# Output projection: first two row tiles stored, loaded and normalised within attention, norms one tile ahead

**Trace summary.** The page is one execution under the profiler, slowest core; times in us unless marked ns, Lnnn a source line. Parts: engine busy times, 40 slices in busy tenths (PEclk is TensorE's granted clock), DMA queues, the critical chain, the costliest instruction groups (busy, mean ns, idle before and its releaser), DMA issues.

```text
span 2757.1 us, 40503 instructions
## 1 busy us (share of the span) xinstructions
PE 2702.5 (98%) x14774; PEld 2248.6 (82%) x14774; DVE 1553.7 (56%) x2361; ACT 1043.3 (38%) x2069; POOL 1077.5 (39%) x818
## 2 busy tenths in 40 slices
PE   9999999999998999999998999999999999999998
PEld 9888888788887887888886888888888887788876
DVE  3356655577784332333337666668766665654364
ACT  6433333366684223232334333335333332222332
POOL 7644444311011113112126455555554543552252
PEclk9999999999999999999999999999999999999999
DMA  8757868544495333123235233335333327544454
GB/s 283 241 174 259 269 203 276 198 137 147 123 248 191 129 130 138 58 81 92 81 124 174 89 115 115 99 100 195 115 115 100 100 88 244 211 144 141 137 180 131
DMA packets 260105, 425.38 MB, mean 154 GB/s; under 512 B 18256, under 2 KB 157520, under 8 KB 258896
## 3 DMA queue, kind: packets, MB, share of 16 engines
q1 hardware_dynamic: 222512, 355.29, 39.1%
q10 hardware_dynamic: 37408, 67.65, 7.8%
HBM read 282.35 MB, written 135.27 MB: 151 GB/s over the span
## 4 chain that ended last, share of the span: by engine, by line
PE 55%; DVE 2%; DMA 2%; POOL 1%; ACT 1%; issue 1%; SPq 1%; POOLq 0%; ACTq 0%; DVEq 0%
PE gu_acc L51 10%; PE gu_acc L53 10%; PE gu_acc L52 10%; PE down_acc L51 4%; PE down_acc L52 4%; PE down_acc L53 4%; PE cross_sum_o L51 2%; PE cross_sum_s L51 2%; PE cross_sum_s L53 2%; PE cross_sum_o L53 2%; PE cross_sum_o L52 2%; PE cross_sum_s L52 2%; DVE gu_t L2549 0%; PE cross_turned L2227 0%; PE cross_turned L1945 0%
## 5 line engine op out<-in xcount | busy, mean ns | idle before, releaser
L51 PE MATMUL gu_acc<-gu_t,shared_m 128*128 128x512 f32 x704 | 274.8, 390 | 5.7 <-DVE gu_t L2549 5.7
L52 PE MATMUL gu_acc<-gu_t,shared_m 128*128 128x512 f32 x704 | 273.9, 389 | 0.0
L53 PE MATMUL gu_acc<-gu_t,shared_m 128*128 128x512 f32 x704 | 273.9, 389 | 0.0
L350 POOL TENSOR_TENSOR front_wq_lo<-front_wq_raw,front_wq_hi 128x1024 fp32r<-128x1024 f32 x72 | 179.3, 2492 | 200.2 <-ACT front_wq_hi L346 200.0
L2492 ACT ACTIVATE shared_m<-kept_x 128x512 fp32r<-128x512 f32 x175 | 109.3, 628 | 211.0 <-PE gu_acc L53 190.6
L51 PEld LDWEIGHTS gu_acc<-gu_t,shared_m 128*128 128x128 f32 x704 | 132.2, 188 | 36.3 <-issue 5.4
L53 PEld LDWEIGHTS gu_acc<-gu_t,shared_m 128*128 128x128 f32 x704 | 132.2, 188 | 27.5
L52 PEld LDWEIGHTS gu_acc<-gu_t,shared_m 128*128 128x128 f32 x704 | 132.2, 188 | 27.2
L346 ACT ACTIVATE front_wq_hi<-front_wq_raw 128x1024 fp32r<-128x1024 f32 x72 | 76.1, 1057 | 184.7 <-PE qkv_acc L53 95.0
L51 PE MATMUL gu_acc<-shared_m 128*128 128x512 f32 x352 | 138.0, 392 | 2.9 <-POOL shared_m L2465 2.5
L52 PE MATMUL gu_acc<-shared_m 128*128 128x512 f32 x352 | 137.6, 391 | 0.0
(11 more groups left out here) (353 smaller groups left out, 7563.5 us busy)
## 6 DMA issues: line engine op xcount, KB each, us to landing
front_wq_raw<-in_w_in ACTq DMA_DIRECT2D x69, 512.0 KB, 4.1
head_h<-qk_d SPq DMA_DIRECT2D x48, 512.0 KB, 5.4
ahead_w_even<-in_w_gate SPq DMA_DIRECT2D x44, 512.0 KB, 4.5
kept_x<-in_w_up SPq DMA_DIRECT2D x44, 512.0 KB, 4.3
a_d<-gu_a_mix SPq DMA_DIRECT2D x88, 256.0 KB, 3.2
a_d<-gu_a SPq DMA_DIRECT2D x66, 256.0 KB, 4.1
kept_x<-in_w_down SPq DMA_DIRECT2D x56, 256.0 KB, 4.8
shared_m<-a_d SPq DMA_DIRECT2D x19, 704.0 KB, 4.3
```

The costliest lines, as they stand in the source:

```text
L51: pe.matmul(out, l_hi, r_hi, start=first, stop=False)
L52: pe.matmul(out, l_hi, r_lo, start=False, stop=False)
L53: return pe.matmul(out, l_lo, r_hi, start=False, stop=last)
L350: pool.tensor_tensor(self.lo[:, i % Q_SLOTS, :], self.raw[:, i % Q_SLOTS, :], raw(self.hi[:, i % Q_SLOTS, :]), ALU.subtract).then_inc(self ...
```

**Timings so far.**

| quantity | value |
|---|---|
| time, median of 3 | 2760.76 us |
| profiled execution: its time / its span | 2758.91 / 2757.1 us |
| TensorE (PE) busy | 2702.5 us, 98% |
| VectorE (DVE) / ScalarE (ACT) / GpSimd (POOL) busy | 1553.7 / 1043.3 / 1077.5 us |
| PE busy of 909 to 933 us | 24.00 us, clock 1.00 |
| PE busy of 852 to 856 us | 2.02 us, clock 1.00 |
| PE busy of 856 to 858 us | 0.28 us, clock 0.84 |
| clock in 858 to 860 / 860 to 862 us | 0.50 / 0.81 |
| products of the output projection | x768, 389 ns median, first start 861.2 us, last 1052.9 us |

**Task.**

```python
oa = window_sink_gqa(qa, ka, va, sinks[l])            # (1, 2048, 512)
ob = chunk_relbias_attention(qb, kb, vb, rel_bias[l]) # (1, 2048, 512)
mix = jnp.concatenate([rmsnorm(oa, g_grp_a[l]), rmsnorm(ob, g_grp_b[l])], axis=-1)
x = x + mix @ w_out[l]                                # (2048, 1024) @ (1024, 1024)
```

**Modification.** The last column block is stored in three pieces: row tiles 0 and 1, tiles 2 to 7, tiles 8 to 15. The first goes out at step 93, before the second, and the loads of row tiles 0 and 1 wait for it and no longer for the second piece. Both tiles are squared by ScalarE between steps 97 and 98, ahead of the last two copies of the values; GpSimd and VectorE finish both norms in attention. The stage behind waits until both later pieces have landed. Within it each tile's Square, root and scaling stand one tile earlier in the order of their engine, so that VectorE scales tile n+2 before it adds tile n to the residual.

```diff
@@ stage_attention, gpsimd
                 norm.pool_rsqrt(pool, 0, 0)
+                norm.pool_rsqrt(pool, 1, 1)
@@ stage_attention, scalar
                 def store_last(z):
 
-                    act.wait_ge(s_out, NS - (1 - z) * HT // 2)
+                    a, b = ((0, 2), (2, HT), (HT, NT))[z]
+                    act.wait_ge(s_out, NS - (NT - b) // 2)
                     cols = (N_PAIR - 1) * P
-                    act.dma_start(mix_d[z * HALF:(z + 1) * HALF, cols:cols + P].rearrange("(i p) c -> p i c", p=P),
-                                  out[:, 1, z * HT:(z + 1) * HT, :]).then_inc(s_last if z else s_st[1], 16)
+                    act.dma_start(mix_d[a * P:b * P, cols:cols + P].rearrange("(i p) c -> p i c", p=P),
+                                  out[:, 1, a:b, :]).then_inc(s_last if z else s_st[1], 16)
...
                         if step == job_end(J) + 5:
                             store(J)
+                    if step == NS - 3:
+                        store_last(0)
                     if step == NS + 1:
-                        store_last(0)
-                act.wait_ge(s_wlo, KT)
-                norm.start_act(act)
-                norm.act_square(act, 0, 0, 0)
-                store_last(1)
+                        store_last(1)
+                        act.wait_ge(s_wlo, KT)
+                        norm.start_act(act)
+                        norm.act_square(act, 0, 0, 0)
+                        norm.act_square(act, 1, 1, 0)
+                store_last(2)
@@ stage_attention, vector
-                norm.start_dve(dve)
-                norm.dve_scale(dve, 0, 0)
+                    if step == NS + 2:
+                        norm.start_dve(dve)
+                        norm.dve_scale(dve, 0, 0)
+                norm.dve_scale(dve, 1, 1)
@@ stage_mix, sync, gpsimd, scalar and vector each
-                sp.wait_ge(weight.s_last, 16)
+                sp.wait_ge(weight.s_last, 32)
@@ stage_mix, gpsimd
                 def pair(i, more):
-                    norm.pool_rsqrt(pool, i * 2 + 1, 1)
                     pool.wait_ge(s_mhi, i + 1)
...
                     if more:
                         norm.pool_rsqrt(pool, i * 2 + 2, 0)
+                        norm.pool_rsqrt(pool, i * 2 + 3, 1)
@@ stage_mix, scalar
                 def pair(i, more):
-                    shape(i * 2 + 1, 1, i)
+                    turned_high(i * 2 + 1, 1)
                     act.wait_ge(s_m, 32)
...
                     if more:
-                        shape(i * 2 + 2, 0, i + 1)
+                        norm.act_square(act, i * 2 + 2, 0, i + 1)
+                        turned_high(i * 2 + 2, 0)
+                        norm.act_square(act, i * 2 + 3, 1, i + 1)
@@ stage_mix, vector
                         if more or j == 0:
-                            shape(n + 1, (j + 1) % 2)
+                            turned_low(n + 1, (j + 1) % 2)
+                        if more:
+                            norm.dve_scale(dve, n + 2, j)
                         dve.wait_ge(s_res[j], 16 * i + 16)
```

More of the change, by code:

```diff
@@ L1634, in _ @@
             def _(pool):
-                pool.wait_ge(weight.s_last, 16)
+                pool.wait_ge(weight.s_last, 32)
                 make_identity(room, pool, ident_next, s_ident_next)
                 def pair(i, more):
-                    norm.pool_rsqrt(pool, i * 2 + 1, 1)
                     pool.wait_ge(s_mhi, i + 1)
@@ L1656, in turned_high @@
                         norm.act_hi(act, n, b, m_hi[:, j, 4 * b:4 * b + 4, :])
[L1658 to L1662, removed]
+                act.wait_ge(weight.s_last, 32)
                 turned_high(0, 0)
@@ L1681, in _ @@
             def _(dve):
-                dve.wait_ge(weight.s_last, 16)
+                dve.wait_ge(weight.s_last, 32)
                 dve.sem_inc(s_sum, 4)
@@ L1689, in turned_low @@
                         norm.dve_lo(dve, n, b, m_lo[:, j, 4 * b:4 * b + 4, :], m_hi[:, j, 4 * b:4 * b + 4, :])
-                def shape(n, j):
-                    norm.dve_scale(dve, n, j)
-                    turned_low(n, j)
                 turned_low(0, 0)
```

**Effect.** The edit hardly moved the run time (+0.22%).

| | before | changed |
|---|---|---|
| median of 19 runs | 2760.76 us (2757.07 to 2764.45) | 2765.63 us (2762.22 to 2772.16) |
| ratio of all runs | | 1.0022, 95% interval 1.0016 to 1.0028 (of the medians alone 1.0018) |
| profiled execution: time / span | 2758.91 / 2757.1 us | 2768.06 / 2766.3 us |

What follows compares the result with a forecast made beforehand. TensorE was taken to bound the output projection, so only the handover from attention counted: the first product 2.2 us earlier, the later stall unchanged. Sum 2760.8 - 2.2 = 2758.6 us, range 2755.8 to 2761.5.

Steps and rivals of the forecast that it cites:

- buys nothing: Output projection: putting each norm a tile ahead gains no time, as no TensorE wait but tile 2's for m_d is left.
- Row loads and Squares: Handover from attention: rows land at about 846 us, four Squares of about 2.65 us in all start at about 846.6.
- the forecast's way to 2768 us: Attention's end: rows land at about 853 behind a 1 MB store, ScalarE delays two steps six microseconds; slower by over 0.2%: 0.04.
- a forecast of 1.5: Attention's end: Squares ahead of ScalarE's last two value copies move the copy of 847.84 to about 849.3, last step by 1.5 us.
- The last store: Attention's end: no longer held behind the Squares, it leaves at about 852.8 us instead of 853.06 and lands at about 856.2.
- First product: Projection's start: TensorE idles under 1 us, transposes take 1.0 instead of 1.94 us, first product at 859.0 instead of 861.16.
- The later stall moves along with m_d's issue and stays: Projection, tile 2: TensorE's 2.5 us wait, behind ScalarE's 6.3 us wait for m_d, shifts with m_d's issue and is not removed.
- the forecast's 2.2 us: Whole kernel: the saving from the earlier first product, taken in full off 2760.8 us.

**Why the prediction was wrong: it took the new order for harmless.**

**The main cause, outside the forecast.** The forecast said that norming a tile ahead "buys nothing", as TensorE had no other wait to lose, and gave it no price. This step failed. VectorE's scaling of tile n+2 had been put ahead of its adds of tile n, and the load of those rows stands in SyncE's order behind the adds of tile n-1. So adds, load, Square, root, scaling and adds closed to a round of 12.34 us, against 11.79 us that TensorE needs for a row tile. TensorE starved from 957 us on, and from the transposes of tile 3 to the last product it took 162.8 instead of 158.5 us in the profiled runs. With only the scaling put back behind the adds the kernel took 2761.07 us instead of 2765.63 (1.0005 of the kernel before instead of 1.0022); with only the load issued ahead of the adds, 2761.13 us (1.0004). Either cut takes some three quarters of the loss away, and what is left is not clear of zero. Before the change the same round had two tiles' time, 23.58 us, to go round once. The order was judged by whether TensorE waits for the scaled rows; it had to be judged by what then stands in line behind the scaling.

**Row loads and Squares: right.** The rows were forecast to land early, at about 846 us, and the Squares not to wait for them. The loads were issued at 844.19 us, 4.1 us ahead of the last row maximum, landed some 4 us later, and the Squares ran without a wait at 851.10. So the forecast's way to 2768 us, rows at 853 behind the 1 MB store, is not what made the kernel slower: that the time came near it is chance. The Squares move the two last copies: from the last row maximum to the copy it took 4.05 us before and 5.24 after, 1.2 us against a forecast of 1.5.

**The store's issue: missed.** The forecast gave the new small store no price. Issued right behind a 1 MB store on ScalarE's queue it held ScalarE for 3.08 us, and attention's end came 1.5 us later (1.5 and 3.1 us in two other traces with this order). With the small store a step later, and the scaling behind the adds, the issue took 0.38 us and the kernel 2759.82 us.

**The last store: wrong by half a microsecond.** It was to leave 0.3 us earlier after the last row maximum and left 0.2 us later (9.27 before, 9.51 us after). GpSimd's root of tile 0 waited 4.02 us, at its end for VectorE, since VectorE gives its start signal only behind the last but one division; so the scaling, 1.42 us from 855.76, ran into the last division, at 857.37, on which the store waits.

**First product: about right in its own stretch.** It was to come 2.2 us earlier. It came 14.80 us behind the last row maximum instead of 17.37, 2.6 us sooner, of which the late end of attention takes 1.5 back. The transposes took 1.06 us at clock 1.00, where they had taken 1.94 us at a clock fallen to 0.50, as forecast. The clock was luck in part. In all five traces with this handover TensorE waited 1.7 us for the copy behind the Squares; in three of them the granted clock then fell to 0.50 (854 to 856 us), the 30 idle turns took 4.7 to 4.8 us instead of 3.44, and the first product came 16.3 to 16.6 us behind, a gain of only about 1 us.

**"The later stall moves along with m_d's issue and stays": wrong.** It grew from 2.5 to 4.4 us. Tile 2 waits for `m_d` and for its own rows; both loads are tied to the landing of the last store and to more than 5 MB of transfers behind it, not to the first product. From the release of the stage (its first load) to tile 2's transposes: 857.38 to 881.18 is 23.8 us before, 861.06 to 884.99 is 23.9 us after, and 23.8 us in three of the other kernels. An earlier first product between the two only lengthens the wait. With ScalarE's copy and GpSimd's subtraction of `m_d` moved behind the norm of tile 2, in a kernel with the new and one with the old handover, the times were 2755.11 and 2755.30 us: with the new handover the rows of tile 2 are issued behind `m_d` and take 16.2 instead of 7.9 us. So without the round, too, little of the forecast's 2.2 us is to be seen: with the scaling behind the adds and the small store a step later the transposes of tile 3 come 50.38 us behind the last row maximum instead of 50.87, and the kernel takes 0.9997 of the time before; the interval, 0.9988 to 1.0006, does not exclude 2.2 us.

**What stays open.** The new order in the old kernel takes 1.0005 (0.9997 to 1.0014) of the time before, the rest of the change without it 1.0005, both together 1.0022: more than the sum. The round was 11.97 us in the first and 12.34 us in the last, mostly by slower row transfers (5.1 and 5.4 us on average); what slows them was not tried. And 1.2 us of the profiled loss is a longer low clock behind tile 2's wait; the kernel with the load ahead of the adds had the same wait of 4.37 us and not that (13.48 us from tile 2's to tile 3's transposes against 14.66). The Trainium skill calls the number of products at the low clock "run-variable" in "TensorE: Matmul & The Clock Gate", Part 1; these two traces, though of two kernels, agree. Nor is it known what the later parts of the kernel add: they took 1701.1 to 1703.9 us in the eight profiles, though no change touches their code.

**What to carry to other kernels.**

Before an operation is moved ahead in an in-order engine, follow what it waits for round to the engine's own next work: a prefetch step put ahead of the step that frees its transfer closes a loop, and its length (12.34 us here) then competes with the bottleneck's period (11.79 us) times the tiles it spans, whatever slack the trace of before showed: spanning two tiles it cost nothing, spanning one it made up most of the 0.22% lost here. Issue the transfer ahead of the wait, or leave the operation behind. And an earlier start is worth only what the next gate leaves of it: look which transfers the stage's second and third piece wait for, and in which order the engines will issue them once all are released at the same moment.

**What the runs showed of the hardware.**

- The issue of a store to `mix_d` took ScalarE 0.38 us, but 3.06 to 3.30 us right behind the issue of a 1 MB store of 2048 pieces of 512 bytes, and ScalarE's next work waited for it: 2.1 to 2.4 us of "issue" before the copy. 3.4 us behind that store the issue took 0.38 us again.
- A load of 512 KB landed 5.3, 7.0 and 7.9 us after its issue when issued 1.1 us ahead of a 4 MB load of another queue (two pieces of 2 MB), 10.0 and 10.1 us after it when 0.25 us ahead, 13.2 us when between the two pieces, and 16.2 and 16.4 us when 0.4 us behind the second.
- After TensorE's wait at tile 2 the granted clock fell to 0.50 in every trace that has the wait. It was at 1.00 again within 4.4 us of the transposes' start after a wait of 2.5 us (before), and within 4.5 and 6.4 us after waits of 4.37 us (the rows loaded early, and the changed kernel). Behind waits of 1.7 and 0.6 us at attention's end it fell to 0.50 in three traces and stayed at 1.00 in two.
